# Router of a mixture of experts: list of tokens by slot made on the chip's own memory, rows turned behind the logits, combination by tiles of 128 tokens

**Profiler page.** How to read it: one execution, slowest core, us unless ns; L and a number is a source line. 1 busy time by engine, 2 the same in 40 slices (tenths; PEclk the granted TensorE clock), 3 DMA queues, 4 the chain that set the end, 5 groups by cost and what they waited for, 6 DMA issues and landing times. The chain is left out here.

```text
span 3866.0 us, 44669 instructions
## 1 busy us (share of the span) xinstructions
PE 2701.5 (70%) x17677; PEld 1970.6 (51%) x17677; DVE 2223.4 (58%) x4122; ACT 537.4 (14%) x1041; POOL 1331.2 (34%) x1088
## 2 busy tenths in 40 slices
PE   5877443767970175899965473879998777587774
PEld 4756442554420164778754452758887656322221
DVE  6543898887859878778888888252222633100001
ACT  1120002100000012222211100132222210000001
POOL 0000367675777666567655455000000000100000
PEclk7988776788985597989976786979999788799997
DMA  7611689897999997899988798413332233899996
GB/s 275 205 44 55 224 297 339 275 373 288 360 350 372 361 342 261 277 339 362 368 303 272 238 356 292 136 43 95 98 102 64 77 131 110 335 427 428 428 428 283
DMA packets 446736, 1006.32 MB, mean 260 GB/s; under 512 B 30525, under 2 KB 292039, under 8 KB 431175
## 3 DMA queue, kind: packets, MB, share of 16 engines
q0 software_dynamic: 151200, 549.54, 38.6%
q1 hardware_dynamic: 262948, 406.66, 29.2%
q10 hardware_dynamic: 32387, 47.38, 3.4%
HBM read 972.01 MB, written 31.47 MB: 260 GB/s over the span
## 5 line engine op out<-in xcount | busy, mean ns | idle before, releaser
L1268 POOL DMA_INDIRECT ring<-in_peer_u_dram,index x512 | 696.8, 1361 | 760.9 <-POOLq L190 418.8
L1268 POOL DMA_INDIRECT ring<-in_peer_v_dram,index x512 | 597.6, 1167 | 337.7 <-DVE h_rows_b L1349 163.9
L334 PE MATMUL bank<-hT,weights 128*128 128x256 f32 x2240 | 513.2, 393 | 179.8 <-DMA weights<-in_w_in_dram 87.9
L334 PEld LDWEIGHTS bank<-hT,weights 128*128 128x128 f32 x2240 | 441.5, 198 | 250.9 <-issue 104.1
L1513 PE MATMUL bank<-hT,weights 128*128 128x256 f32 x1792 | 426.2, 393 | 53.7 <-DVEq L149 25.9
L1513 PEld LDWEIGHTS bank<-hT,weights 128*128 128x128 f32 x1792 | 340.3, 194 | 106.2 <-issue 55.4
L1349 DVE SCALAR_TENSOR_TENSOR h_rows_b<-ring,coef,h_rows_b 128x1024 f32<-128x1024 f32 x254 | 325.6, 1282 | 37.0 <-DMA ring<-in_peer_v_dram,index 9.9
L1343 DVE SCALAR_TENSOR_TENSOR ring<-ring,h_rows_a 128x1024 f32<-128x1024 f32 x256 | 304.8, 1220 | 62.9 <-DMA ring<-in_peer_u_dram,index 60.6
L1343 DVE SCALAR_TENSOR_TENSOR ring<-ring,h_rows_b 128x1024 f32<-128x1024 f32 x256 | 299.3, 1220 | 13.0 <-DMA ring<-in_peer_u_dram,index 7.7
L2480 POOL MEMSET weights<- 128x1024 f32 x1 | 1.0, 957 | 871.3 <-POOLq L160 871.3
L2696 PE MATMUL bank<-xp_ring,weights 128*64 128x512 f32 x1024 | 252.3, 650 | 67.2 <-DMA xp_ring<-in_w_exp_gate_dram 48.7
(11 more groups left out here) (513 smaller groups left out, 3959.8 us busy)
## 6 DMA issues: line engine op xcount, KB each, us to landing
xp_ring<-in_w_exp_gate_dram SPq DMA_DIRECT2D x16, 4096.0 KB, 35.7
xp_ring<-in_w_exp_up_dram SPq DMA_DIRECT2D x16, 4096.0 KB, 33.4
xp_ring<-in_w_exp_down_dram SPq DMA_DIRECT2D x16, 4096.0 KB, 34.4
weights<-in_w_in_dram SPq DMA_DIRECT2D x112, 512.0 KB, 4.0
weights<-in_w_in_dram SPq DMA_DIRECT2D x54, 1024.0 KB, 10.8
weights<-in_w_out_dram SPq DMA_DIRECT2D x16, 1024.0 KB, 13.1
weights<-in_peer_w_query_dram SPq DMA_DIRECT2D x16, 1024.0 KB, 7.9
weights<-in_w_up_ssd_dram SPq DMA_DIRECT2D x16, 1024.0 KB, 11.7
```

The costliest lines, as they stand in the source:

```text
L334: ins = pe.matmul(m.ps[b][:, 0:TH], m.weights[:, s, k, c * P:(c + 1) * P], rhs(k), start=(k == 0), stop=(k == k_tiles - 1))
L1268: pool.indirect_dma_start(out=self.ring[:, n % RING, :], out_offset=None, in_=self.tables[table], in_offset=bass.IndirectOffsetOnAxis(ap=s ...
```

**Starting point.**

| what | before |
|---|---|
| time, median of 3 runs | 3864.57 us |
| profiled execution: time, span | 3868.05 us, 3866.0 us |
| busy PE, DVE, ACT, POOL | 70%, 58%, 14%, 34% |
| mean granted TensorE clock | 0.829 |
| median landing of a 4096 KB expert weight tile, whole kernel (gate, up, down) | 35.7, 33.4, 34.4 us |
| landing of the 2048 KB store of h_kept | 8.9 us |
| landing of a 512 KB store of y_rows of the expert loop (ACT queue), beside weight loads | 11.2 us |
| issues of the 8 stores of zeros (SyncE queue), from 3278.16 us | 32.10 us long |
| DMA share and rate, 3303 to 3315 us | 1.00, 385 GB/s |
| DMA share and rate, 3315 to 3325 us | 1.00, 377 GB/s |
| DMA share and rate, 3325 to 3335 us | 0.36, 125 GB/s |
| DMA share and rate, 3375 to 3403 us (expert loop) | 1.01, 420 GB/s |
| last store's issue to the end | the stores are issued from 3855.37 us on, over 3.92 us; the span ends at 3866.0 us |

**Reference program.**

```python
def hier_moe(h, w_rg, b_rg, w_re, b_re, w_gate, w_up, w_down):
    ht = h.reshape(T, D)                                  # T = 512, D = 1024
    g_logits = (ht @ w_rg + b_rg)                         # 4 groups
    g_prob = jax.nn.softmax(g_logits, axis=-1)
    grp = jnp.argmax(g_logits, axis=-1)
    g_w = jnp.take_along_axis(g_prob, grp[:, None], axis=1)[:, 0]
    e_logits = (ht @ w_re + b_re).reshape(T, 4, 8)
    e_logits = jnp.take_along_axis(e_logits, grp[:, None, None], axis=1)[:, 0]
    top_p, top_i = lax.top_k(jax.nn.softmax(e_logits, axis=-1), 2)
    gate = g_w[:, None] * top_p / jnp.sum(top_p, axis=-1, keepdims=True)
    expert = grp[:, None] * 8 + top_i
    # for each token, over its two experts e (hidden width 512):
    #   y += gate * (silu(h @ w_gate[e]) * (h @ w_up[e])) @ w_down[e]
    ...
# the block: x = x + hier_moe(rmsnorm(x, ffn_norm), ...); out = rmsnorm(x, final_norm)
```

**Change tried.**

- The block that turns hT back is gone. The 32 transposes stand behind the logits' products in the router's block, ScalarE copies the banks out and issues the store of h_kept, and ScalarE waits for that store at the block's end. The router's weights are loaded in the block of the norm.
- The list of tokens by slot is made without DRAM. For each of the 8 columns of assignments, VectorE makes a 128 x 128 one-hot of the place in the block and a 128 x 24 one-hot of the block times the token's number; eight products sum them into a 128 x 24 bank, which is the table of columns.
- The ranks come from three products over 128 columns (with a running sum over the tiles, made by VectorE) in place of 14 over 32 columns. The count of extra blocks takes two VectorE instructions in place of 13, and the list of extra experts and the gates are worked out behind the slots.
- xT is turned to rows behind the list, with the copies on ScalarE.
- The zeros in y_rows are stored two stages earlier, in the two blocks of after_first of the second half of the tokens: issued behind the weight prefetch of the first block, waited for in the second.
- The combination takes the root, the reciprocal and the scaling tile by tile, one tile behind the sums.

```diff
-def norm(m, src, dst, scale, shift=None, sq=None):
+def norm(m, src, dst, scale, shift=None, sq=None, other=None):
...
+
+            if other:
+                other(block)
...
-def turn_forward(m, half, src, name, gate, then=None):
+def turn_forward(m, half, src, name, gate, then=None, other=None):
...
+
+        if other:
+            other(block)
...
-def after_first(m, half, rows, cols, at, then):
-
-    turn_forward(m, half, rows, f"peer{half.j}", m.mod[:, 5 * KT:6 * KT], then)
-    norm(m, half.x, half.x, cols[:, at["final"]:at["final"] + KT], sq=half.h)
+def after_first(m, half, rows, cols, at, then, others=(None, None)):
+
+    turn_forward(m, half, rows, f"peer{half.j}", m.mod[:, 5 * KT:6 * KT], then, others[0])
+    norm(m, half.x, half.x, cols[:, at["final"]:at["final"] + KT], sq=half.h, other=others[1])
+
+
+def zeros(m, own, dst):
+
+    zero, cleared, stored = own.enter_context(m.nc.sbuf_tensor("zero", [P, D], F32)), m.sem("zero_made"), m.sem("zeros_stored")
+    blocks = dst.shape[0] // P
+
+    def start(block):
+        @block.gpsimd
+        def _(pool):
+            pool.memset(zero[:, :], 0.0).then_inc(cleared, 1)
+
+        @block.sync
+        def _(sp):
+            sp.wait_ge(cleared, 1)
+            for b in range(blocks):
+                sp.dma_start(dst[b * P:(b + 1) * P, :], zero[:, :]).then_inc(stored, 16)
+
+    def wait_for(block):
+        @block.sync
+        def _(sp):
+            sp.wait_ge(stored, 16 * blocks)
+
+    return start, wait_for
...
@@ -2409,11 +2439,10 @@
         def _(sp):
             for dst, src in parts:
                 sp.dma_start(dst, src).then_inc(landed, 16)
-            sp.wait_ge(landed, 16 * len(parts))
-    return w, b, load
...
-def route(m, w, bias, gate, dest, extra_expert, slot_token, meanwhile, x_rows, y_rows):
+    return w, b, load, lambda eng: eng.wait_ge(landed, 16 * len(parts))
...
+def route(m, w, bias, router_landed, gate, dest, extra_expert, columns, meanwhile, store_rows, h_stored, h_rows, x_rows):
...
@@ -2446,7 +2475,17 @@
         base = sb("mo_base", [P, TT, TOP])
         count = sb("mo_count", [P, NE])
         more = sb("mo_more", [P, NE])
-        tmp32 = sb("mo_tmp32", [P, NE])
+        above = sb("mo_above", [P, NE, T // SLOT - 1])
+        steps = sb("mo_steps", [P, T // SLOT - 1])
+        earlier = sb("mo_earlier", [P, TT + 1, NE])
+        slots = sb("mo_slots", [P, P])
+        blocks = sb("mo_blocks", [P, BLOCKS])
+        place = sb("mo_place", [P, 2, TT * TOP], U32)
+        placef = sb("mo_placef", [P, 2, TT * TOP])
+        spare = m.weights[:, :, :, :].rearrange("p s k c -> p (s k c)")[:, TT * D:7 * D]
+        hot_slot = spare[:, 0:TT * TOP * P].rearrange("p (n s) -> p n s", s=P)
+        xe = spare[:, D:D + EXTRA * NE].rearrange("p (x n) -> p x n", n=NE)
+        hot_block = sb("mo_hot_block", [P, TT * TOP, BLOCKS])
         ends = sb("mo_ends", [P, NE])
         starts = sb("mo_starts", [P, NE])
...
@@ -2454,80 +2493,80 @@
         up32 = sb("mo_up32", [P, NE])
         before = sb("mo_before", [P, P])
         token = sb("mo_token", [P, TT])
-        xe = sb("mo_xe", [P, EXTRA, NE])
         upx = sb("mo_upx", [P, EXTRA])
         xf = sb("mo_xf", [P, EXTRA + 1])
-        zero = m.weights[:, :, :, :].rearrange("p s k c -> p (s k c)")[:, 7 * D:8 * D]
-        logits_made, ex_made, counted, ready, dest_made = (
-            m.sem(f"mo_{x}") for x in ("logits", "exps", "counted", "iotas", "dest_made"))
-        zeroed, scattered = m.gathers[16:18]
-        x_turned, y_zeroed = m.sem("mo_x_turned"), m.sem("mo_y_zeroed")
+        logits_made, ex_made, counted, ready = (m.sem(f"mo_{x}") for x in ("logits", "exps", "counted", "iotas"))
+        h_turned, x_turned, rows_kept = (m.sem(f"mo_{x}") for x in ("h_turned", "x_turned", "rows_kept"))
+        spread, listed = m.sem("mo_spread"), m.sem("mo_listed")
         with nc.Block() as block:
...
             @block.sync
             def _(sp):
                 meanwhile(sp)
-                sp.wait_ge(ready, 1)
-                for q in range(EXTRA_PAIRS):
-                    sp.dma_start(y_rows[(PAIRS + q) * P:(PAIRS + q + 1) * P, :], zero[:, :]).then_inc(y_zeroed, 16)
-                sp.wait_ge(y_zeroed, 16 * EXTRA_PAIRS)
             @block.gpsimd
             def _(pool):
                 c = m.pool
                 iota = lambda ap, pat, b, cm: c.link(pool, pool.iota(ap, pat, base=b, channel_multiplier=cm,
                                                                      allow_small_or_imprecise_dtypes=True))
-                c.link(pool, pool.memset(zero[:, :], 0.0))
                 iota(down4[:, :], [[-1, NG]], NG, 0)
                 iota(up32[:, :], [[1, NE]], 0, 0)
                 iota(upx[:, :], [[1, EXTRA]], 0, 0)
                 iota(token[:, :], [[P, TT]], 0, 1)
+                iota(steps[:, :], [[SLOT, T // SLOT - 1]], SLOT, 0)
+                iota(slots[:, :], [[1, P]], 0, 0)
+                iota(blocks[:, :], [[1, BLOCKS]], 0, 0)
                 c.link(pool, pool.memset(ones32[:, :], 1.0))
                 c.link(pool, pool.memset(before[:, :], 1.0))
                 pool.affine_select(out=before[:, :], in_=before[:, :], compare_op=ALU.is_gt, fill=0.0, base=0,
                                    pattern=[[1, P]], channel_multiplier=-1).then_inc(ready, 1)
-                pool.wait_ge(ready, 1)
-                pool.dma_start(slot_token, zero[0:BLOCKS, 0:P]).then_inc(zeroed, 16)
-                pool.wait_ge(zeroed, 16)
-                pool.wait_ge(dest_made, 1)
-                for t in range(TT):
-                    for j in range(TOP):
-                        n = t * TOP + j
-                        pool.indirect_dma_start(
-                            out=slot_token.rearrange("b (s a) -> (b s) a", a=1),
-                            out_offset=bass.IndirectOffsetOnAxis(ap=dest[:, n:n + 1], axis=0),
-                            in_=token[:, t:t + 1], in_offset=None).then_inc(scattered, 16)
-                pool.wait_ge(scattered, 16 * TT * TOP)
...
             def _(pe):
+                def turn(src, done, banks):
+                    for n in range(2 * TT):
+                        if n >= len(banks) or done is x_turned:
+                            pe.wait_ge(rows_kept, (2 * TT if done is x_turned else 0) + n - len(banks) + 1)
+                        for j in range(4):
+                            ins = pe.transpose(banks[n % len(banks)][:, j * P:(j + 1) * P],
+                                               src[:, 4 * (n % 2) + j, n // 2 * P:(n // 2 + 1) * P], m.ident[:, :])
+                        ins.then_inc(done, 1)
+
+                router_landed(pe)
                 for t in range(TT):
                     for k in range(KT):
                         ins = pe.matmul(m.ps[0][:, t * 64:t * 64 + NG + NE], m.hT[:, k, t * P:(t + 1) * P], w[:, k, :],
                                         start=(k == 0), stop=(k == KT - 1))
                 ins.then_inc(logits_made, 1)
+                turn(m.hT, h_turned, m.ps[4:8])
                 pe.wait_ge(ready, 1)
                 pe.wait_ge(counted, 1)
-                for t in range(TT):
-                    for u in range(t + 1):
-                        ins = pe.matmul(m.ps[1][:, t * NE:(t + 1) * NE], (before if u == t else m.ones)[:, :], both[:, u, :],
-                                        start=(u == 0), stop=(u == t))
-                for u in range(TT):
-                    ins = pe.matmul(m.ps[2][:, 0:NE], m.ones[:, :], both[:, u, :], start=(u == 0), stop=(u == TT - 1))
-                ins.then_inc(counted, 1)
-                pe.wait_ge(dest_made, 1)
-                for n in range(2 * TT):
-                    for j in range(4):
-                        ins = pe.transpose(m.ps[n][:, j * P:(j + 1) * P],
-                                           m.xT[:, 4 * (n % 2) + j, n // 2 * P:(n // 2 + 1) * P], m.ident[:, :])
-                    ins.then_inc(x_turned, 1)
+                pe.matmul(m.ps[1][:, 0:TT * NE], before[:, :], both[:, :, :].rearrange("p t n -> p (t n)"), start=True, stop=False)
+                pe.matmul(m.ps[1][:, 0:TT * NE], m.ones[:, :], earlier[:, 0:TT, :].rearrange("p t n -> p (t n)"),
+                          start=False, stop=True)
+                pe.matmul(m.ps[2][:, 0:NE], m.ones[:, :], earlier[:, TT, :], start=True, stop=True).then_inc(counted, 1)
+                for n in range(TT * TOP):
+                    pe.wait_ge(spread, 2 * n + 2)
+                    ins = pe.matmul(m.ps[3][:, 0:BLOCKS], hot_slot[:, n, :], hot_block[:, n, :],
+                                    start=(n == 0), stop=(n == TT * TOP - 1))
+                ins.then_inc(listed, 1)
+                turn(m.xT, x_turned, m.ps[4:8])
             @block.scalar
             def _(act):
+                def keep(dst, done, banks):
+                    for n in range(2 * TT):
+                        act.wait_ge(done, n + 1)
```

(178 more changed lines are left out.)

8 lines of the change are left out of this document (removed).

**Estimate beforehand.** It took latency alone to count where the change acts, ahead of a DMA-bound expert loop. Router 26 us plus combination 3 minus zeros 6 gave 23 us gained: 3841 us, 8 times in 10 between 3829 and 3852.

**After the run.** Change in run time: -0.48%.

| what | before | changed |
|---|---|---|
| time, median of 9 runs each | 3864.57 us | 3850.37 us |
| lowest to highest | 3857.66 to 3887.33 us | 3837.13 to 3856.62 us |
| ratio, 95% interval | | 0.9952, 0.9931 to 0.9974 |
| profiled execution: time, span | 3868.05, 3866.0 us | 3837.13, 3835.3 us |
| mean granted TensorE clock | 0.829 | 0.833 |

The change saves about 14 us, 0.5%. The profiled execution of the changed kernel is the fastest of its nine. The two profiled executions differ by 30.7 us, and most of that difference beyond 14 us is not the change's: the program reaches the second half's after_first, ahead of everything that the diff touches, at 2414.3 us in one and at 2396.6 us in the other. In the eight profiled kernels of this study that moment lies at 2396.6, 2407.1, 2408.4, 2414.3, 2415.0, 2416.3, 2418.6 and 2419.9 us, in no order of their edits.

A forecast was written before the change was run, and what follows sets the result against it.

The forecast's parts named there:

- The DMA engines bound the start of the experts: End of the router's block: four tiles and 2 MB of h_kept keep the engines busy until about 3305 us; block waits.
- Every microsecond by which the experts start earlier is kept: Expert loop: runs with DMA engines full, so an earlier first product is kept whole if the ring's four tiles have landed.
- Nothing but latency counts: Where the change acts, ahead of the expert loop: only latency was said to matter.
- The computing steps: Router: 6 us to the experts' one-hots, 2 ranks, 5 slots, 4 list: near 3292 us, xT turned at 3299.
- The wrong term: Logits in the router: start near 3262 us and take the same 12.47 us as before.
- The gain of the router: Router to first transposes of gathered rows: block ends about 3305 us, transposes near 3311 us, 26 us gained.
- The small writes queue behind 22 MB of tiles and zeros: Router before the change: reason given for the longest gap, last scatter at 3313.04 us to its table's read at 3329.32.
- The price of the zeros: Two blocks of after_first: eight more issues behind the prefetch and the wait for 8 MB lengthen them 4 to 10 us, 6 lost.
- The combination: End of the kernel: last scaling ends about 2 us earlier and only one store is left behind it, 3 us gained.
- The strongest rival: Router: store of h_kept crawls beside tiles, gathers land late, router gives only 8 us; with zeros backing up, 3874 us.
- Its other part: Second half of the strongest rival: the zeros back up the queue as they did before for over 20 us.

**Why the prediction came out right in its direction and too large.**

**What made the kernel faster.** The experts' first product came 22.6 us earlier after the start of the router (55.6 us in place of 78.2). Of these, 19.4 us are the end of the router's block (48.3 us into the stretch in place of 67.8), and 3.1 us are the read and turning of the table in DRAM, which fell away. The block ends with the DMA engines' backlog in both kernels, and that backlog became smaller, by the 4.2 MB of zeros (9.8 us at 430 GB/s, an estimate), and began 7.8 us sooner, as the block that turned the rows first is gone. It did not come from the faster computing of the list: with the list put back through DRAM (eight scatters, read back and turned), all else as changed, the stretch was 60.9 us, still 17.3 us less than before. Undone one at a time, the parts cost the stretch 11.3 us (zeros stored in the router again), 5.3 us (list through DRAM) and 2.6 us (rows turned ahead of the logits again). They don't add up to 22.6, since each hides behind the others; the zeros are the largest. The 2.6 us are a net figure, as in that kernel the store of h_kept also stood ahead of the tiles again, where it does not hold the block; the kernel was 6.8 us slower in this stretch than the kernel that turned the rows behind the logits and had the store between the tiles. The ranks in three products took TensorE from 6.2 us to 0.8 us and lie wholly in the hidden part: the list was ready 18 us before the block ended. They were not undone alone. All steps from the logits to the slots took 11.5 us in place of 21.3; with the old ones the list would stand at 40 us and xT's rows at 46, just ahead of the block's end at 48.3, an estimate from these numbers. So they are free here, and would not be if the backlog ended sooner.

**The DMA engines bound the start of the experts: right.** The forecast said that the four tiles and the store of h_kept, not the list, end the block, and that the block waits for that store. In the trace it landed 27.8 us after its issue, when the DMA share fell from 0.99 to 0.36; before the change, issued ahead of the tiles, it took 8.9 us. Issued between the tiles of the first and the second pair of experts it landed after 10.7 us and no longer held the block, and the stretch fell to 51.4 us. The Trainium skill, DMA: Bandwidth & Descriptors, section "Queues, rings and completion order", states that each DMA engine takes turns among the queues for which it has work, a packet at a time. The trace agrees: from 3279 to 3285 us the store's queue and the tiles' queue moved 126 packets each, of 4 KB and of 16 KB, so the store had a fifth of the rate, 87 of 430 GB/s.

**Every microsecond by which the experts start earlier is kept: right.** From their first product to the combination the experts took 493.2 us before and 494.6 us after, and 493.2 to 495.6 us in all eight kernels, with no clear order by the router's 51.4 to 78.2 us. "Nothing but latency counts" holds for the program behind the router; within the router it was the bytes in flight that counted.

**The computing steps: right in their sum, one term off.** The list was forecast 30 us behind the start of the logits and xT's rows at 37 us; they stood at 30.4 and 36.1 us. The wrong term had no effect: the logits were to take the same 12.47 us and took 13.84 us. TensorE had stood idle for 10.5 us ahead of them, where it had turned rows for 6.5 us before the change, and the granted clock over them was 0.50 (the level of 1.2 GHz) in place of 0.56. All five kernels that begin with the logits show the 13.84 us, the three that turn rows first 12.44 to 12.47 us.

**The gain of the router, 26 us forecast, 22.6 measured: the term was mis-sized.** The drain was put 43 us behind the start of the logits (3262 to 3305); the store landed at 47.3 us and the first gather was issued at 48.3 us. Four tiles of 4096 KB and 2048 KB of rows are 18.9 MB, which take 44 us at the 428 to 431 GB/s of the windows, and the engines ran full only some 2 us after the start. From the landing to the first transposes it then took 5.5 us, where 6 had been assumed, so these stood at 52.8 us, not at the 49 implied.

**"The small writes queue behind 22 MB of tiles and zeros": wrong as put.** Tiles and zeros are 21 MB. Before the change the scatters landed 8.4 us after their issue at most, so the last one was in by about 3321, and the table was read only at 3329.3: SyncE was waiting for the stores of zeros, 18.7 us. With the zeros moved alone the table was read 59.7 us into the stretch in place of 67.8. The step named the right bytes and the wrong waiter. It cost the forecast nothing, as the sum for the kernel after does not use it.

**The price of the zeros, 6 us forecast, 7.2 measured: right in kind.** SyncE's eight issues took 6.7 us behind the prefetch and the block ended with them; in five kernels with the zeros there the stretch was 38.4 to 38.6 us, in two without them 31.3 and 31.6 us. The first of the two blocks carries nearly all of it (13.1 us in place of 6.3). With ScalarE issuing the zeros the stretch was 41.1 us.

**The combination, 3 us forecast, 1.9 measured.** From the first issue of the combination the last scaling ended at 24.5 us in place of 26.0 us, and the last store took 6.6 us to the end of the span in place of 7.1: a single store behind it costs nearly what four did. Six kernels with the change have 30.9 to 31.6 us here, the two without it 33.1 and 33.0 us.

**The sum.** 26 + 3 - 6 = 23 us was forecast, 22.6 + 1.9 - 7.2 = 17.3 us is what the touched stretches show, and 14.2 us is the difference of the medians, whose interval reaches from 10 to 27 us. So 3850.37 us lies near the upper end of the range of 3829 to 3852 us. The missing 5.7 us are 3.4 of the router, 1.2 of the zeros and 1.1 of the combination; the further 3 us lie within the interval of the totals. The strongest rival, a store of h_kept that crawls beside the tiles, was true in its cause (27.8 us), but the drain bounded its price, and the router gave 22.6 us, not 8. Its other part did not come: the issues of the zeros held their queue for 6.7 us behind 4 MB, not for over 20 us as behind the 19 MB of tiles and rows.

**What to carry to other kernels.**

Before shortening a chain of small steps that feeds a phase bound by DMA, look at the last wait of the block ahead of it and at the DMA share in that gap: if the engines are full until the gap ends, only fewer bytes, an earlier start, or another order in the queue moves it, and the steps are free to be slow up to that end. A transfer in small packets that is waited for should go ahead of a stream of large ones or into a gap between them, not beside it: here that was worth 4.3 us. Bytes moved to a quiet stage are not free either if a block there ends with the queue that issues them. And where the part ahead of the change scatters by 23 us between profiled executions, compare stretches between fixed instructions, not two profiled totals.

**What the runs showed of the hardware that had not been expected.**

- Two queues share the DMA engines by packets and not by bytes: a 2 MB store in 4 KB packets on ScalarE's queue beside 16.8 MB of loads in 16 KB packets on SyncE's took 27.8 to 30.7 us to land, in four kernels; ahead of the loads on SyncE's queue it took 8.0 to 8.9 us, in three kernels, and between them 10.7 us. With 1 KB packets on SyncE's queue beside 4 KB packets on ScalarE's it was the other way round: 176 packets to 175, 0.18 MB to 0.64 MB in 2 us.
- A gather of 128 rows, in 4 KB packets, had its rows ready to be turned 4.5 us after its issue on idle DMA engines, and 11.5 to 11.6 us after it when it was issued beside the tiles. In one of these kernels its queue had 83 packets to the tiles' 82.
- Four prefetches of 1 MB took SyncE 5.6 to 5.9 us to issue, and 13.5 us when ScalarE put 4 MB on the engines beside them: the time to issue depends on the backlog, whoever made it. Eight stores of 512 KB took it 6.7 us behind 4 MB and 32.1 us behind 19 MB.
